# The normalised row of the expert dots in SBUF instead of PSUM, with a down-row ring of nine buffers instead of ten

### What is the reference?

```python
# h: normalised row of a token, e: its 128 experts, g: their gates (8 heads x 16)
act = jax.nn.gelu(jnp.einsum('tkd,td->tk', peer_u[e], h))   # up rows, the "dots"
out = jnp.einsum('tk,tkd->td', g * act, peer_v[e])          # down rows, the "mix"
# peer_u, peer_v: 16384 rows of 1024 f32 for each layer
```

### Which lines change?

The row `h2` gets a tile of 1024 f32 a partition in SBUF in place of the one in PSUM. The dots now read both inputs, the ring buffer and this row, from SBUF. To make room, `ringV` has nine buffers of 1024 f32 in place of ten, and `ringU` keeps its ten. All else, the tables of counts too, stays; the orders of waits follow from NU and NV.

```diff
-NU, NV = 10, 10
+NU, NV = 10, 9
...
-        h2p = ps("h2p", D)
+        h2g = sb("h2g", D)
...
-                        v.tensor_tensor_reduce(out=buf[:, :], in0=buf[:, :], in1=h2p[:, :],
+                        v.tensor_tensor_reduce(out=buf[:, :], in0=buf[:, :], in1=h2g[:, :],
                                                scale=1.0, scalar=0.0, op0=ALU.mult, op1=ALU.add,
                                                accum_out=acts[:, k:k + 1]).then_inc(S["dots"], 1)
...
-                    note(v.tensor_copy(h2p[:, :], hh[:, :]))
+                    note(v.tensor_copy(h2g[:, :], hh[:, :]))
```

### What did one profiled run look like?

How to read it: one execution, slowest core, us unless ns; L and a number is a source line. 1 busy time by engine, 2 the same in 40 slices (tenths; PEclk the granted TensorE clock), 3 DMA queues, 4 the chain that set the end, 5 groups by cost and what they waited for, 6 DMA issues and landing times. The chain is left out here.

```text
span 3289.6 us, 30934 instructions
## 1 busy us (share of the span) xinstructions
PE 1773.9 (54%) x10458; PEld 917.9 (28%) x10458; DVE 2179.6 (66%) x5828; ACT 278.1 (8%) x795; POOL 1951.9 (59%) x2067
## 2 busy tenths in 40 slices
PE   6868373656537573344546455375735557333345
PEld 5446240422315140131224223051313324000000
DVE  5466949686587849774577855778576886855430
ACT  1111110001000110000100010001100010000000
POOL 0013466667566766545766675657666676677765
PEclk9687585868658685576777777687866777566656
DMA  6679799999999999887999999999999999999997
GB/s 257 278 285 384 277 415 409 403 408 412 412 387 409 410 415 409 337 354 283 412 412 399 411 410 415 388 409 409 414 411 390 412 408 412 390 409 410 410 396 317
DMA packets 311970, 1265.38 MB, mean 385 GB/s; under 512 B 34917, under 2 KB 35197, under 8 KB 301318
## 3 DMA queue, kind: packets, MB, share of 16 engines
q0 software_dynamic: 294912, 1073.87, 82.5%
q1 hardware_dynamic: 14598, 157.29, 11.7%
q10 hardware_dynamic: 2304, 32.25, 2.4%
HBM read 1259.07 MB, written 4.21 MB: 384 GB/s over the span
## 5 line engine op out<-in xcount | busy, mean ns | idle before, releaser
L1033 DVE CUSTOM_DVE_ANT_0 ringU<-ringU,h2p 128x1024 f32<-128x1024 f32 x1024 | 1213.4, 1218 | 613.5 <-DMA ringU<-in_peer_u,idx_g 506.5
L629 PE MATMUL py<-ringV,wm 128*32 128x512 f32 x3976 | 775.3, 915 | 1046.2 <-DMA ringV<-in_peer_v,idxP 935.4
L305 POOL DMA_INDIRECT ringV<-in_peer_v,idxP x994 | 947.0, 953 | 558.7 <-PE py L629 288.7
L294 POOL DMA_INDIRECT ringU<-in_peer_u,idx_g x944 | 896.9, 950 | 487.5 <-DVE acts L1033 249.8
L629 PEld LDWEIGHTS py<-ringV,wm 128*32 128x32 f32 x3976 | 153.5, 144 | 1526.5 <-issue 1425.4
L733 PE MATMUL pj<-hT,wring 128*128 128x128 f32 (+1 forms) x2560 | 308.8, 283 | 13.7 <-ACT hT L424 13.3
L733 PEld LDWEIGHTS pj<-hT,wring 128*128 128x128 f32 (+1 forms) x2560 | 299.1, 193 | 42.0 <-issue 24.1
L294 POOL DMA_INDIRECT ringU<-in_peer_u,idx_w x80 | 75.1, 939 | 253.7 <-DVE gate_w L1544 229.6
L931 PE MATMUL pj<-wring,mixT 128*128 128x512 f32 x256 | 117.4, 618 | 0.7 <-ACT mixT L399 0.7
L644 PE MATMUL pj<-ident,wk 128*128 128x128 f32 x168 | 41.6, 350 | 125.5 <-DVE wk L1411 73.9
L886 PE MATMUL pw<-ckvT_all,hh 128*128 128x128 f32 (+3 forms) x128 | 68.0, 637 | 54.1 <-DVE cols L1417 52.3
(11 more groups left out here) (322 smaller groups left out, 2087.9 us busy)
## 6 DMA issues: line engine op xcount, KB each, us to landing
wring<-in_w_in SPq DMA_DIRECT2D x24, 2048.0 KB
wring<-in_w_out SPq DMA_DIRECT2D x16, 2048.0 KB
wring<-in_peer_w_q SPq DMA_DIRECT2D x16, 2048.0 KB
wring<-in_w_mod SPq DMA_DIRECT2D x10, 2048.0 KB
ringV<-in_w_mod ACTq DMA_DIRECT2D x10, 2048.0 KB, 11.9
ringV<-in_peer_v,idxP POOLq DMA_INDIRECT x994, 11.5
ringU<-in_peer_u,idx_g POOLq DMA_INDIRECT x944, 12.0
ringU<-in_w_mod ACTq DMA_DIRECT2D x4, 2048.0 KB, 12.2
```

The lines of the kernel that those rows point to most:

```text
L294: pool.indirect_dma_start(out=buf[:, :], out_offset=None, in_=ux, in_offset=bass.IndirectOffsetOnAxis(ap=idx[:, k:k + 1], axis=0),).then_i ...
L305: pool.indirect_dma_start(out=buf[:, :], out_offset=None, in_=vx, in_offset=bass.IndirectOffsetOnAxis(ap=idx[:, at:at + 1], axis=0),).then ...
L629: mm = t.matmul(py[32 * j:32 * j + 32, c * 512:(c + 1) * 512], wm[e % 2][:, at:at + 32], summed(4 * m + j)[0][:, c * 512:(c + 1) * 512], s ...
L1033: v.tensor_tensor_reduce(out=buf[:, :], in0=buf[:, :], in1=h2p[:, :], scale=1.0, scalar=0.0, op0=ALU.mult, op1=ALU.add, accum_out=acts[:, ...
```

### How long did it take before?

| | |
|---|---|
| time, median of 3 runs | 3289.33 us (3285.14 to 3293.74) |
| profiled execution: time, span | 3291.36 us, 3289.6 us |
| DVE busy | 2179.6 us (66%) |
| POOL busy | 1951.9 us (59%) |
| PE busy | 1773.9 us (54%) |
| indirect row DMAs | 2048 of 512 KB, 1073.87 MB, 82.5% of the 16 DMA engines' span |
| all DMA | 1265.38 MB, mean 385 GB/s |

### What was expected?

From 583 us on, row transfers (1.27 us a row group) were taken to bound the kernel, POOL close behind (1.24 us). 430 - (427 - 180), about 180 us, on 3290 us gave 3470 us, 8 in 10 between 3360 and 3590.

### Did it help?

Change in run time: +4.5%.

The changed kernel took 3441.78 us (median of 9 runs, 3424.62 to 3449.66) against 3290.1 us before (10 runs): a ratio of 1.0454, 95% interval 1.0435 to 1.0473, slower by about 150 us. The profiled executions differ by the same: spans of 3439.7 and 3289.6 us.

What follows compares the result with a forecast made beforehand.

Steps and rivals of the forecast that it cites:

- Held issues: On POOL: every issue starting inside a dot with both inputs in SBUF is held to the dot's end, 1.44 for 0.94 us.
- No faster dot: On DVE: the dot itself should not get shorter with its row in SBUF; kept at 1.22 us.
- The amount held: On POOL, seven legs behind 583 us: 896 dots x 0.48 us, 430 us more.
- pattern for bursts: Dots back to back every 1.14 us: the next issue comes 0.10 us into a dot, held 1.04 us; 0.52 us a dot.
- second case: Issues at random phase to the dots: held about 0.44 us for each dot.
- The amount absorbed: POOL's 427 us of buffer waits behind 583 us take up slower issue, except 180 us from leg ends and late mix steps.
- The ring: Nine down buffers for ten: a few row times of 1.27 us, under 10 us.

### Why was the prediction right?

**The cause.** The kernel got slower, 3290 to 3442 us, because GpSimd issues the row transfers later. A dot that reads both inputs from SBUF holds an indirect-DMA issue that starts inside it until about its end: 0.94 us becomes up to 1.99 us, and GpSimd is busy 2289.3 us in place of 1951.9. Plain delay put in front of the issues (a memset on GpSimd), with nine down buffers, the row of the dots in PSUM and nothing held, gave 3432 us for 328 us of delay. The change itself added 339 us and took 9 us longer. So neither VectorE's own reads nor the transfers lose anything that matters beside it.

**Held issues, seen in one instance before.** The prediction took the rule from a single place in the trace of before, where the same custom operation with two SBUF inputs met an issue, 1.44 us in place of 0.94. That was right for 472 issues. One place was thin ground, but the same trace has more, and it shows that the rule isn't one of the custom operation alone. A TENSOR_TENSOR of 1.22 us with both inputs in SBUF stands in the kernel 16 times, and all 13 issues that started inside one were held and took 1.38 to 1.67 us. The 14 issues that started inside additions and products of the same length with one input in PSUM (`py`) took 0.94 us at most. Of the four issues that started early enough inside the custom operation of that single place to be held, two were; the other two, 0.04 and 0.06 us into it, took 0.94 us.

```profile
1309.92 1.22 DVE L1531 TENSOR_TENSOR wk<-hT,iotaH 128x2048 bf16<-128x2048 bf16 x1
1310.42 1.53 POOL L305 DMA_INDIRECT ringV<-in_peer_v,idxP  x1 [0.30 <-issue]
```

The Trainium skill, SBUF — State Buffer, section "SBUF: two separate sides", says that VectorE and GpSimd share one pair of ports, and that a VectorE operation with two SBUF inputs contends for it with GpSimd operations that read SBUF. The trace agrees as to which dots hold an issue: after the change all 274 issues that started 0.1 to 1.0 us into a dot were held, before it the longest of 898 inside a dot took 1.01 us. The hold ends 1.10 us after the dot's start, 0.13 us ahead of its recorded end.

**No faster dot.** The dot was kept at 1.22 us; it measured 1.225 us after and 1.218 before.

**The amount held, too high.** The prediction reckoned 0.48 us for each dot, 430 us in the seven legs behind the first. In these legs GpSimd was busy 295 us longer, 0.33 us a dot (337 us in the whole kernel). Its pattern for bursts, dots in close succession, is real: an issue released at the end of one dot is followed by the next 1.24 us later, which is held 1.05 us in the dot after the next. Its second case, issues at random places in a dot, is where the size went wrong. Of the 832 issues that started inside a dot, 341 did so more than 1.0 us into it, where they were held only 17 us together; before, 141 of 898 came so late. Another 216 dots had no issue start inside them (126 before). Of the 341, 205 stood in dots that had waited for their row. Such dots follow the landings, and where the landings follow at the pace of the issues, the two engines stay in step. In the timeline after:

```profile
3019.12 0.94 POOL L294 DMA_INDIRECT ringU<-in_peer_u,idx_g  x1 [0.30 <-issue]
3019.16 1.22 DVE L1033 CUSTOM_DVE_ANT_0 ringU<-ringU,h2g 128x1024 f32<-128x1024 f32 x1
...
3020.36 0.94 POOL L305 DMA_INDIRECT ringV<-in_peer_v,idxP  x1 [0.31 <-issue]
3020.37 1.24 DVE L1033 CUSTOM_DVE_ANT_0 ringU<-ringU,h2g 128x1024 f32<-128x1024 f32 x1
...
3021.61 0.94 POOL L305 DMA_INDIRECT ringV<-in_peer_v,idxP  x1 [0.30 <-issue]
3021.63 1.23 DVE L1033 CUSTOM_DVE_ANT_0 ringU<-ringU,h2g 128x1024 f32<-128x1024 f32 x1
```

Each of these dots starts 0.02 us after its row has landed (landing events at 3019.14, 3020.35 and 3021.61 us), and each issue a little before its dot, so nothing is held. Over the whole kernel, the 345 dots that started within 0.06 us of their row's landing held issues for 0.19 us each on average, and the other 679 for 0.40 us.

**The amount absorbed, too high as well, with one term left out.** The prediction let GpSimd's waits for free buffers take 247 us; in these legs they took 206. It forgot that the 0.30 us gap in front of an issue does not go with the wait: 42 us came back so. That gives 295 - 206 + 42 = 131 us, of the 133 us by which the seven legs grew, against the 183 us of the forecast. So the mechanism was right, and the number came near partly by luck: the held time was put 135 us too high, and what the waits take off, less the gaps that come back, 83 us too high, so the two errors pull apart.

**Why waits absorb at all.** Before, transfers and GpSimd were within 0.03 us of each other per row group by the prediction's estimate, 1.27 us against 1.24. Over the kernels with nine down buffers, held issues and plain delay alike, the first 102 us of delay cost 14 us, 165 us cost 37, and from 283 to 339 us each microsecond cost three quarters of one (93 to 136). This fits delay being cheap only as long as waits for free buffers can take it up and the transfers, not their issue, set the pace; no run takes the two apart.

**The ring, too low.** Nine down buffers for ten were put under 10 us, on the ground that the mix takes four rows at a time and has two whole steps ahead either way. With the ring changed alone the kernel took 3305.4 us, 16 us more (11 to 21), and GpSimd waited 24 us longer for the mix and 14 us less for the dots. Which of these waits reach the end wasn't followed.

**Left open.** Ten down buffers beside the SBUF row were not tried; the share of the row is a difference, 3441.8 - 3305.4 = 136 us, with nine buffers in both kernels.

### What carries over to other kernels?

Where GpSimd issues indirect DMAs at nearly the pace of the transfers, try to keep one input of each long VectorE operation in PSUM. Here the dot itself cost the same either way (1.22 us), but with both inputs in SBUF it held up the issues. To price such a move, look in the trace for places where operations of that kind already meet an issue, and count how many issues start inside such operations, not how many operations there are. Look also at what ends the operation's own wait: one that follows a landing can fall into step with the issues. Then take off what the engine's waits can absorb, but leave in the fixed gap in front of each issue.

### What did the runs show of the hardware?

- The contest is not even. An issue that starts inside a two-SBUF-input dot is held up to 1.05 us; a dot that meets an issue is lengthened by less than 0.1 us (1.30 us the longest of 1024), and every dot of 1.26 us or more started within 0.05 us of an issue. The line between the two is sharp: after the change none of the 34 issues that started up to 0.038 us after a dot's start was held, and all of the 422 that started 0.042 to 1.0 us after it were. The Trainium skill, SBUF — State Buffer, section "SBUF: two separate sides", says that whichever operation starts first keeps the ports for its whole instruction; for these issues the runs show otherwise. The dot at 3013.34 us after the change started when the issue of 3012.24 us had 0.89 us still to run, and took its 1.22 us all the same.
- Two engines with periods near each other can lock. With the row of every other dot in SBUF the engines fell into a period of 2.29 us, and half as many SBUF dots added 283 us to GpSimd's busy time where all of them add 339 us; the same number in blocks of eight added 165 us.
- A memset of 0.18 us in front of each issue added only 0.05 us from issue to issue, since most of it went into the gap of 0.30 us.
- The copy of the row from SBUF to SBUF took 0.69 us (0.90 us in three of eight cases) where that to PSUM took 1.23 us; eight copies, so it hardly counts.
